# A residual reload in half-width pieces, an earlier gate split, a later pair of VectorE sums, and output scaling in pairs of tiles

**Profile.** One profiled execution on the slowest core, in us unless ns is written; L12 is line 12 of the kernel. 1 busy time (PEld: TensorE's weight loads), 2 busy tenths in 40 slices (PEclk: granted clock), 3 DMA queues, 4 the chain that ended last, 5 costly groups with the idle time before them and its releaser, 6 DMA issues.

```text
span 1914.2 us, 37507 instructions
## 1 busy us (share of the span) xinstructions
PE 1835.3 (96%) x14824; PEld 1810.9 (95%) x14824; DVE 1510.2 (79%) x2321; ACT 1066.4 (56%) x1539; POOL 291.9 (15%) x372
## 2 busy tenths in 40 slices
PE   6999998999999999979999999979999999999896
PEld 6999998998999999979999999979999999999896
DVE  7889976768589799758689798857785897988575
ACT  6656655445456565545466565634544665656353
POOL 0011011340110110202110101113202101011022
PEclk9999999999999999989999999989999999999898
DMA  5656679522345765884355766883223656659641
GB/s 168 155 152 180 149 192 268 155 80 67 117 138 144 182 173 154 231 193 143 125 141 137 197 162 155 240 206 109 78 89 111 166 149 184 165 154 259 163 136 46
DMA packets 80545, 297.16 MB, mean 155 GB/s; under 512 B 9136, under 2 KB 11472, under 8 KB 79104
## 3 DMA queue, kind: packets, MB, share of 16 engines
q1 hardware_dynamic: 52576, 184.87, 30.5%
q0 software_dynamic: 27808, 110.03, 26.6%
HBM read 267.00 MB, written 25.74 MB: 153 GB/s over the span
## 4 chain that ended last, share of the span: by engine, by line
PE 78%; DMA 11%; DVE 7%; issue 3%; ACT 1%; POOL 0%; DVEq 0%; SPq 0%; POOLq 0%; ACTq 0%
PE main L751 19%; PE main L717 18%; PE main L756 10%; PE main L913 8%; PE aux L751 7%; DMA w_lo<-weights_dram 4%; DMA x<-d_part 4%; PE aux L913 4%; PE aux L756 4%; PE aux L1015 2%; DMA x<-x_spill 2%; PE main L806 2%; PE aux L717 1%; PE aux L963 1%; DVE w_lo L1676 1%
## 5 line engine op out<-in xcount | busy, mean ns | idle before, releaser
L751 PE MATMUL main<-part_hi,w_hi 128*128 128x260 f32 x1296 | 330.1, 285 | 10.2 <-DVE tmp L1835 6.4
L751 PE MATMUL main<-part_lo,w_hi 128*128 128x260 f32 x1296 | 327.5, 284 | 0.0
L751 PEld LDWEIGHTS main<-part_hi,w_hi 128*128 128x128 f32 x1296 | 245.9, 190 | 13.5 <-DVE tmp L1835 8.4
L756 PE MATMUL main<-part_hi,w_lo 128*128 128x260 f32 x1296 | 218.0, 286 | 39.0 <-DMA w_lo<-weights_dram 39.0
L751 PEld LDWEIGHTS main<-part_lo,w_hi 128*128 128x128 f32 x1296 | 245.7, 190 | 0.0
L1153 ACT ACTIVATE w_hi<-tau 128x1024 fp32r<-128x1024 f32 x104 | 110.3, 1060 | 217.0 <-PE main L756 192.4
L756 PEld LDWEIGHTS main<-part_hi,w_lo 128*128 128x128 f32 x1296 | 182.7, 191 | 40.9 <-DMA w_lo<-weights_dram 40.9
L621 POOL DMA_DIRECT2D w_lo<-weights_dram x104 | 92.4, 889 | 813.2 <-ACT w_lo L1141 813.2
L717 PE MATMUL main<-part_hi,w_hi 128*128 128x260 f32 x944 | 192.7, 285 | 2.0 <-DVE tmp L1719 2.0
L751 PE MATMUL main<-sig,w_hi 128*128 128x260 f32 x1280 | 187.2, 290 | 4.5 <-issue 4.5
L717 PE MATMUL main<-part_hi,w_lo 128*128 128x260 f32 x944 | 190.0, 283 | 0.0
(11 more groups left out here) (326 smaller groups left out, 4542.9 us busy)
## 6 DMA issues: line engine op xcount, KB each, us to landing
raw<-weights_dram SPq DMA_DIRECT2D x344, 512.0 KB, 3.7
w_lo<-weights_dram POOLq DMA_DIRECT2D x104, 512.0 KB, 6.4
d_part<-tmp POOLq DMA_DIRECT2D x64, 260.0 KB, 5.2
x<-d_part POOLq DMA_DIRECT2D x8, 2080.0 KB, 16.7
x_spill<-x POOLq DMA_DIRECT2D x6, 1040.0 KB, 4.7
x<-x_spill POOLq DMA_DIRECT2D x3, 2080.0 KB, 12.2
x<-x_in_dram SPq DMA_DIRECT2D x4, 520.0 KB, 6.9
x<-tmp POOLq DMA_DIRECT2D x4, 520.0 KB, 3.7
```

The source lines that it names most:

```text
L751: pe.matmul(ps, hi_w[:, w], xx(k), start=(start and k == 0 and b == 0), stop=False, skip_group_check=True)
L756: last = pe.matmul(ps, lo_w[:, k * P:(k + 1) * P], hi_x(k), start=False, stop=(stop and k == KH - 1), skip_group_check=True)
```

**Timings so far.**

| what | value |
|---|---|
| median of 3 runs | 1915.42 us (1915.09 to 1916.64) |
| profiled execution | 1915.94 us, span 1914.2 us, mean granted clock 0.982 |
| PE busy | 1835.3 us (96%) |
| DVE, ACT, POOL busy | 1510.2 (79%), 1066.4 (56%), 291.9 us (15%) |
| PE's waits for the DMA `w_lo<-weights_dram`, whole run | 39.0 us in 9 waits, longest 7.8 |
| of these, from 0 to 75 us | 1.8 us, 1 wait |
| from 300 to 350, 795 to 840, 1740 to 1810 us | 8.0 us in 2, 6.1 in 1, 8.8 in 2 |
| from 840 to 1200 us | 4.2 us, 1 wait |
| granted clock from 320 to 326 us | 0.61, with 34 matmuls in 6.00 us; 35 in the next 4.00 us at 1.00 |
| ACT idle after the first silu (31.31 us, 0.64 us long) | 2.03 us |
| `x<-d_part` DMA, first, second addition to landing | medians 18.5 and 14.1 us |

**Reference program.**

```python
for i in range(2):
    x = x + 0.5 * swiglu(rms_norm(x, n_ffn1[i]), w_gate1[i], w_up1[i], w_down1[i])   # hidden width 2816
    x = x + hybrid_mix(rms_norm(x, n_mix[i]), ...)       # chunked gMLP heads and RG-LRU heads, then w_out
    x = x + 0.5 * swiglu(rms_norm(x, n_ffn2[i]), w_gate2[i], w_up2[i], w_down2[i])
    x = x + sigmoid(rms_norm(x, n_ple[i]) @ w_ple_gate[i]) * (p[i] @ w_ple_proj[i])
y = rms_norm(x, n_final)
```

**Change tried.** The residual comes back in two halves of four tiles, each with a semaphore of its own. The additions of the partials become four DMAs of half the size; one is issued behind the `gate_low` of step 7 and three behind that of step 8, and VectorE waits for each half where it needs it. In the opening of the first FFN the split of the second gate unit stands right behind the first silu on ScalarE. The second and third operations of VectorE's operand sums move behind the bank evacuation and the weight split that followed them. At the end GpSimd scales three half tiles in place of seven, VectorE the rest in pairs of tiles, the second square root stands ahead of a copy, and a hand-placed table load is gone.

```diff
@@ -274,7 +274,7 @@
         def vn_tile(t):
             return 2 * (NCH + 1) + 1 + t + 1
 
-        Y_POOL = XT - 1
+        Y_POOL = 3
         CS_STEPS = 2 * CONV - 1
         LAM_STEPS = 25
         eps = small[:, 0:1]
@@ -311,7 +311,7 @@
         d_second = sem("d_second")
         d_out = [sem(f"d_out{b}") for b in range(4)]
         spilled = sem("spilled")
-        reload_s = sem("reload_s")
+        reload_s = [sem(f"reload_s{q}") for q in range(2)]
         bd_zero = sem("bd_zero")
         p1_copy = sem("p1_copy")
         u2_copy = sem("u2_copy")
@@ -531,8 +531,8 @@
             sp.wait_ge(pst, DEPTH * MT * 3)
             sp.dma_start(st_out, states[:, :, :, :].rearrange("p l m n -> p (l m n)")).then_inc(out_s, 16)
 
-            pieces = ((0, 0, 2, 2, 0), (1, 0, 2, 0, 3), (0, 2, 4, 4, 0), (1, 2, 4, 0, 5),
-                      (0, 4, 6, 6, 0), (1, 4, 6, 0, 7), (0, 6, 8, 7, 1), (1, 6, 8, 0, 9))
+            pieces = ((0, 0, 1, 1, 0), (0, 1, 2, 2, 0), (0, 2, 4, 3, 1), (0, 4, 6, 0, 2), (0, 6, 8, 0, 3),
+                      (1, 0, 2, 0, 4), (1, 2, 4, 0, 5), (1, 4, 6, 0, 6), (1, 6, 8, 0, 7))
             for q, o0, o1, by_pool, by_dve in pieces:
                 if by_pool:
                     sp.wait_ge(y_p, by_pool)
@@ -562,7 +562,8 @@
                     pool.wait_ge(sg_ev, 2 * MT * l)
                     pool.wait_ge(stc, MT * 2 * l)
                     pool.wait_ge(pst, MT * 3 * l)
-                pool.wait_ge(reload_s, 48 * (2 * l + 1))
+                for q in range(2):
+                    pool.wait_ge(reload_s[q], 48 * (2 * l + 1))
                 pool.memset(sum3_home[:, 0:2 * MT * P], 0.0).then_inc(bd_zero, 1)
                 pool.wait_ge(bd_zero, l + 1)
                 pool.dma_start(ln[:, :, :], ln_in[l]).then_inc(par_s, 16)
@@ -633,6 +634,18 @@
 
                 pool.dma_start(d_part[c, :, j, :], T(b)).then_inc(d_out[b], 16)
 
+            def bring(f, q):
+
+                h = slice(q * KH, (q + 1) * KH)
+                pool.dma_start(x[:, h, :], (x_spill if f else x_in)[:, h, :]).then_inc(reload_s[q], 16)
+
+            def add(f, c, q):
+
+                h = slice(q * KH, (q + 1) * KH)
+                pool.wait_ge(reload_s[q], 48 * f + 16 * (c + 1))
+                pool.dma_start(x[:, h, :], d_part[c, :, h, :], accum_op=ALU.add,
+                               max_dma_last_dim=8 * TOK).then_inc(reload_s[q], 16)
+
             def gates(l, which):
 
                 f = 2 * l + which
@@ -663,17 +676,17 @@
                             first_out(t - 2)
                         if c == DOWN_CHUNKS and t == 5:
                             pool.wait_ge(unit, n + 2 * DOWN_PAIRS)
-                            pool.dma_start(x[:, :, :], x_spill if f else x_in).then_inc(reload_s, 16)
+                            bring(f, 0)
                         if c == DOWN_CHUNKS and t == 6:
+                            bring(f, 1)
+                        if c == DOWN_CHUNKS and t == 7:
                             for b in range(4):
                                 pool.wait_ge(d_out[b], 16 * sent_by(f, b))
-                            pool.wait_ge(reload_s, 48 * f + 16)
-                            pool.dma_start(x[:, :, :], d_part[0], accum_op=ALU.add,
-                                           max_dma_last_dim=8 * TOK).then_inc(reload_s, 16)
-                        if c == DOWN_CHUNKS and t == 7:
-                            pool.wait_ge(reload_s, 48 * f + 32)
-                            pool.dma_start(x[:, :, :], d_part[1], accum_op=ALU.add,
-                                           max_dma_last_dim=8 * TOK).then_inc(reload_s, 16)
+                            add(f, 0, 0)
+                        if c == DOWN_CHUNKS and t == 8:
+                            add(f, 0, 1)
+                            add(f, 1, 0)
+                            add(f, 1, 1)
                     n, G = n + 2 * tiles_of(c) + 2, G + 2 * tiles_of(c) + 2
 
             for l in range(DEPTH):
@@ -1224,11 +1237,11 @@
                             x21(stat, 1)
                             ahead(1, S0, S)
                             function(G, ACT.Silu, T(0), T(1))
+                            split_second(S0, S)
                             sigma_hi(stat, 1)
                             x21(stat, 2)
                             sigma_hi(stat, 2)
                             x21(stat, 3)
-                            split_second(S0, S)
                             h_lead(l, G, 0)
                             function(G + 2, ACT.Silu, T(0), T(1))
                             sigma_hi(stat, 3)
@@ -1509,13 +1522,12 @@
                 act.wait_ge(last_ev, q + 1)
                 act.activation(T(1)[:, h], T(0)[:, h], ACT.Sigmoid).then_inc(f_s, 1)
                 if q:
-                    table(ACT.Sqrt)
                     final_root(0)
                 act.wait_ge(x_new, DEPTH * XT + q)
                 act.activation(sq(XT - 1)[:, h], x[:, XT - 1, h], ACT.Square).then_inc(sq_s, 1)
+            final_root(1)
             act.activation(proj[:, XT - 1, :], x[:, XT - 1, :], ACT.Copy,
                            scale=vecs[:, V_GF + XT - 1:V_GF + XT]).then_inc(yg, 1)
-            final_root(1)
 
 
         @block.vector
@@ -1592,10 +1604,17 @@
                     dve.wait_ge(lead_copy, 16 * (f + 1))
                 if f:
                     dve.wait_ge(spilled, 32 * f)
-                a, b = (0, 2) if c == 0 else (2, 0)
+                a = 0 if c == 0 else 2
                 to = sum_raw(i)
                 dve.tensor_tensor(to[:, 0:2, :], v[:, 0:4:3, :] if c == 0 else v[:, 1:3, :],
                                   v[:, a + 1:a + 2, :].broadcast_to([P, 2, HALF]), ALU.subtract).then_inc(sh_raw, 1)
+
+            def sums_raw2(f, c, i):
+
+                at = 3 * sums_of(f, c, i) - 3
+                v = sum_raw(KH - 1) if c == 0 and i == 0 else four(tmp[:, 2:4, :])
+                a, b = (0, 2) if c == 0 else (2, 0)
+                to = sum_raw(i)
                 dve.wait_ge(sh_raw, at + 1)
                 dve.scalar_tensor_tensor(to[:, 2, :], v[:, a, :], -1.0, to[:, SUM_AT[c][1], :],
                                          ALU.mult, ALU.subtract).then_inc(sh_raw, 1)
@@ -1862,8 +1881,15 @@
                         if not last and t >= pairs and k % 2:
                             dve.wait_ge(hf_s, products_of(l, h) + t - pairs + 1)
                             sums_raw(f, c, k // 2)
+                            dve.wait_ge(sh_raw, 3 * sums_of(f, c, k // 2) - 2)
+
+                    def tile_sums2(t):
+                        k = whole - tiles + t
+                        if not last and t >= pairs and k % 2:
+                            sums_raw2(f, c, k // 2)
                         if first and t == 2:
                             sums_raw(f, c, 0)
+                            sums_raw2(f, c, 0)
 
                     def tile_sums_lo(t):
                         k = whole - tiles + t
@@ -1914,6 +1940,7 @@
                         tile_sums(g - 1)
                         c22(g)
                         lo12(n + 2 * g + 2, S + g + 1)
+                        tile_sums2(g - 1)
                         lo_b(n + 2 * g + 2, S + g + 1)
                         c11(g + 1)
                         c21(g)
@@ -1940,6 +1967,7 @@
                         down_lo(d + 1, 2)
                         hidden(t)
                         tile_sums(t)
+                        tile_sums2(t)
                         h_lo(t)
                         tau_next((tau3, tau4))
                         tile_sums_lo(t)
@@ -1958,8 +1986,9 @@
                         hidden(t)
                         h_lo(t)
                         lo(d + 2, 2)
-                        dve.wait_ge(reload_s, 48 * (f + 1))
                         for j in range(XT):
+                            if j % KH == 0:
+                                dve.wait_ge(reload_s[j // KH], 48 * (f + 1))
                             dve.wait_ge(unit, d + j + 1)
                             dve.tensor_tensor(halves(T(j % 2)), pair(down_bank(G, which, c, j)), halves(rstd_b[:, :]),
                                               ALU.mult).then_inc(down_ev, 1)
@@ -2190,9 +2219,17 @@
                 dve.reciprocal(rstd_b[:, H[q]], rstd_b[:, H[q]]).then_inc(rb_s, 1)
             dve.wait_ge(rb_s, 4 * DEPTH + 2)
             dve.wait_ge(yg, XT)
-            dve.tensor_tensor(x[:, o, H[0]], proj[:, o, H[0]], rstd_b[:, H[0]], ALU.mult).then_inc(y_s, 1)
-            for o in range(XT):
-                dve.tensor_tensor(x[:, o, H[1]], proj[:, o, H[1]], rstd_b[:, H[1]], ALU.mult).then_inc(y_s, 1)
+
+            def scale_out(q, o0, o1):
+
+                by = rstd_b[:, H[q]].rearrange("p (a b) -> p a b", a=1).broadcast_to([P, o1 - o0, HALF])
+                dve.tensor_tensor(x[:, o0:o1, H[q]], proj[:, o0:o1, H[q]], by, ALU.mult).then_inc(y_s, 1)
+
+            scale_out(0, 3, 4)
+            scale_out(0, 4, 6)
+            scale_out(0, 6, 8)
+            for o in range(0, XT, 2):
```

(1 more changed line is left out.)

**Forecast.** The prediction took TensorE, busy 96% of the span, to bound the kernel. It summed 33 (waits) + 2 (clock) + 3 (operand sums) + 1 (opening) + 1 (end) = 40 us, giving 1876 us, range 1868 to 1890.

**After the run.** The edit saved 3.0% of the run time.

The kernel now takes 1858.91 us (median of 4 runs, 1858.19 to 1859.47) against 1915.32 us before: a ratio of 0.9704, 95% interval 0.9687 to 0.9721, or 56.4 us less. It was forecast at 1876 us, 1868 to 1890: the direction held, the size did not.

What follows compares the result with a forecast made beforehand.

Steps and rivals of the forecast that it cites:

- The main cause: Third chunk of each FFN: TensorE waits for negated gate weights queued on GpSimd behind additions, 39.0 us in nine waits.
- the slow clock: After the stalls, 34 matmuls took 6.00 us; the change gives back perhaps 2 us more in all.
- the waits: TensorE's waits for negated gate weights in the four reloads should go: 33 us of 39.0.
- The place of the waits: Third chunk of an FFN: the last step's weights land 16.78 us after issue, behind the second addition's traffic.
- half addition of 9 us: Last weights wait behind at most the rest of one half-size addition, estimated at 9 us, half of 18.79.
- the operand sums: Moving VectorE's operand sums later lets the bank evacuation come sooner, worth about 3 of 6.4 us.
- the opening: First FFN's start: the split fits ScalarE's 2.03 us of idle time, VectorE nearly full; about 1 us.
- the end: VectorE's 0.80 and 4.94 us become seven operations of about 0.7 us, small table step goes: about 1 us.

**Why the direction was right and the size was wrong.**

**The main cause held.** TensorE bounded the kernel and lost time in the third chunk of each FFN to negated gate weights that queued on GpSimd behind the additions of the residual. With the new reload alone the kernel took 1862.3 us in place of 1915.5, which is 53.2 of the 56.4 us. The waits for these weights fell from 39.0 us to 0.9, and to 0.2 with the whole change.

**It takes order and size together.** With whole-size additions issued one step later the kernel took 1895.0 us: step 7's weights came in time, but TensorE still waited 5.7 us in the first FFN for step 8's, which stood behind an addition of 20.0 to 21.5 us. With half-size additions all issued ahead of step 8's weights it took 1934.6 us. In the kernel after, only one half addition that has not landed stands ahead of those weights, and it lands at 316.3 us in the first FFN, before TensorE wants the weights at 320.9 us.

A load on GpSimd's queue moved its bytes only when those of the addition ahead of it were nearly all moved. In the first FFN of the kernel before, step 7's weights were issued at 303.76 us, and the first of their 128 packets moved at 314.18 us, while the addition's 512 packets moved from 301.03 to 315.19 us. In the kernel before and in the one with the additions a step later, such weights were issued 10 to 15 us before the end of the addition and landed 2.9 to 4.4 us after it, in all twelve cases. The Trainium skill, "DMA: Bandwidth & Descriptors", section "Two DMAs through the same engine are not ordered", says that within one queue of one DMA engine descriptors start in order, with no promise that an earlier one has finished writing when a later one completes; these packets agree with the starting in order. The same page's section "SWDGE vs HWDGE vs iDMA" says that a DMA which accumulates can be issued by GpSimd alone; no run here tried another engine.

**The step that failed: the slow clock was put at about 2 us for all four reloads.** The forecast named one stretch of one FFN, where 34 matmuls took 6.00 us and the next 35 took 4.00; that is already about 2 us in this stretch alone. The trace of the kernel before has seven such stretches in the four reloads, 44 us long, part of them inside the waits. The four reload stretches became 52.2 us shorter (317.3 to 265.1), and the waits for the weights in them were 37.2 us (39.0 less 1.8 in the opening), which leaves 15.0 us. Counted the other way, TensorE was busy for 29.0 of the 44 us at a granted clock of 0.50, and half of that is 14.5 us. In the first FFN the clock fell to 0.50, 1.2 of 2.4 GHz, while TensorE stood idle for 6.5 us, and it then ran 21 matmuls in 4.63 busy us where 86 run in 10.00 at full clock. With matmuls that feed nothing put into the waits, the clock there stayed at 1.00 at a DMA share of 1.05: the idleness lowered it. The Trainium skill, "TensorE: Matmul & The Clock Gate", section "What's actually happening", says that the clock is throttled by default and that activity releases it; the filled waits agree.

About a third of the 15.0 us is a gain of the clock alone. With the waits filled and the clock kept, the matmuls behind the start on step 8's weights took 5.3 us less in the four reloads. The other 9.7 us lie ahead of that start, nearly all between the two waits, where step 8's weights, still late, set the pace; these came back only when the weights did. The kernel with filled waits took 1919.8 us, no less than before, since its inserted matmuls outlasted the waits by 5.2 us in sum and step 8's weights landed 4.0 us later in sum.

**A second miss: the waits, forecast at 33 us, were 37.2.** A wait of 4.2 us after 840 us was taken for one outside the reloads; it belongs to step 8 of the second FFN's reload and ends at 849.2 us.

**The place of the waits was read wrongly too.** The forecast put them on step 8, behind the second addition. The larger one, 6.5 us in the first FFN, is on step 7 behind the first addition, and the smaller, 1.5 us there, on step 8. The change moves the first addition behind step 7's weights as well, so the sum did not suffer, but that was luck and not part of the forecast's argument. The margin was also smaller than forecast: TensorE was put at step 8's weights near 327 us. With the first wait gone it came to them at 320.9 us in the first FFN, and over the four FFNs they landed only 0.5 to 1.3 us before it.

The forecast's half addition of 9 us took 12.6 to 19.0 from issue to landing, though its own packets moved in 7.2 to 8.5 us in the first FFN; most of the rest is time behind the DMAs ahead of it. x was still in time, as the last half landed at 341.4 us and VectorE began at 343.3 us, on the other half.

**The small terms.** They were forecast at 3 us for the operand sums, 1 for the opening and 1 for the end. The trace of the kernel after against that of the reload alone gives about 1.1, 1.1 and 1.9 us, while its first 23 us, ahead of every changed part, took 0.9 us longer; the medians differ by 3.4 us in all, and the parts were not run alone. At the end VectorE's scaling takes 4.46 us in place of 5.74, and the last store is issued 0.7 us after it in place of 1.4. In the opening the wait for weights went (1.8 us), but the matmuls behind it then waited 3.2 us where they had waited 2.0.

**What to carry to other kernels.**

A small transfer that an engine needs soon should not be issued behind a large one that is needed late; where it must be, cut the large one so that what is ahead of it is short. Do both: order alone gave 20.5 of 53.2 us here, and with all the cut pieces ahead of the weights the kernel was slower than before. When a wait of TensorE is priced, look at the granted clock in every stretch behind such a wait and not in one of them. Slow matmuls ahead of another late arrival were hidden by it here and came back only with it; those behind the last one came back with the clock. A test that fills a wait has to end before the wait does, or it adds time of its own. And read which transfer a wait ended with by its issue time on the queue: two waits in a row can have two different transfers ahead of them.

**What was not expected of the hardware.**

From issue to landing the accumulating DMA hardly got shorter with its size: the half-size additions took 12.6 to 19.0 us (median 14.3) against medians of 18.5 and 14.1 us for whole ones. Its transfer did get shorter: in the first FFN the packets of a half moved in 7.2 to 8.5 us, those of the two whole ones in 14.2 and 11.4 us. Up to two halves and a load of weights were issued and not yet landed at a time, and the packets of each followed those of the one ahead. Issue to landing on a shared queue therefore does not price a transfer here. And of 44 us of half-rate clock in the kernel before, filling the waits removed 37, and only 5.3 us of time came back with them.
